# Reordering three engines' work inside the per-tile loop of an RWKV-7 chunked scan: next tile's operands, the last row of a triangular substitution, and a square

**Profile.** How to read it: one execution, slowest core, us unless ns; L and a number is a source line. 1 busy time by engine, 2 the same in 40 slices (tenths; PEclk the granted TensorE clock), 3 DMA queues, 4 the chain that set the end, 5 groups by cost and what they waited for, 6 DMA issues and landing times. The chain is left out here.

```text
span 1910.3 us, 31216 instructions; the slowest of 8 cores (1883.2 to 1910.3 us)
## 1 busy us (share of the span) xinstructions
PE 1667.8 (87%) x12733; PEld 1387.4 (73%) x12733; DVE 1152.5 (60%) x1782; ACT 701.3 (37%) x1215; POOL 536.2 (28%) x474
## 2 busy tenths in 40 slices
PE   4988899999999999996998966788888887486998
PEld 3777788887878787875777754677667775486997
DVE  7367754656575757567998705755445577744443
ACT  5224422323232323233565414344444553121333
POOL 0142444555555556540000244111111110400000
PEclk9698888899999999997999985777777887687787
DMA  6051112212121212135323234111111110219682
GB/s 210 11 145 45 45 33 50 50 34 67 41 59 40 60 48 52 49 85 123 99 45 99 78 110 128 41 31 36 36 36 22 40 42 20 56 32 288 191 270 80
DMA packets 209952, 144.54 MB, mean 76 GB/s; under 512 B 106527, under 2 KB 189599, under 8 KB 209810
## 3 DMA queue, kind: packets, MB, share of 16 engines
q1 hardware_dynamic: 202482, 125.23, 24.8%
q0 software_dynamic: 5152, 17.18, 2.9%
q10 hardware_dynamic: 2176, 0.13, 0.1%
HBM read 123.05 MB, written 19.47 MB: 75 GB/s over the span
## 5 line engine op out<-in xcount | busy, mean ns | idle before, releaser
L927 POOL TENSOR_TENSOR f_w_lo<-l_ff_w,f_w_hi 128x384 fp32r<-128x384 f32 x120 | 121.5, 1023 | 314.8 <-ACT f_w_hi L804 314.8
L109 PE MATMUL f_up<-l_x_hi,f_w_hi 128*128 128x512 f32 x372 | 150.0, 403 | 0.0
L110 PE MATMUL f_up<-l_x_lo,f_w_hi 128*128 128x512 f32 x372 | 149.3, 401 | 0.0
L111 PE MATMUL f_up<-l_x_hi,f_w_lo 128*128 128x512 f32 x372 | 149.2, 401 | 0.0
L109 PE MATMUL f_dn<-f_a_hi,f_wo_hi 128*128 128x512 f32 x320 | 129.5, 405 | 11.2 <-DVE everywhere L1122 11.2
L111 PE MATMUL f_dn<-f_a_hi,f_wo_lo 128*128 128x512 f32 x320 | 127.9, 400 | 0.0
L110 PE MATMUL f_dn<-f_a_lo,f_wo_hi 128*128 128x512 f32 x320 | 127.8, 399 | 0.0
L1122 DVE TENSOR_TENSOR everywhere<-f_dn,everywhere 128x512 f32<-128x512 f32 x176 | 113.2, 681 | 15.2 <-PE f_dn L111 14.7
L819 ACT ACTIVATE f_t<-f_up,l_taps 128x1024 f32<-128x1024 f32 x42 | 50.7, 1207 | 179.9 <-DVE f_up L1195 168.8
L804 ACT CAST f_w_hi<-l_ff_w 128x384 fp32r<-128x384 f32 x120 | 59.4, 512 | 96.8 <-PE f_dn L111 51.3
L2034 ACT ACTIVATE st_SV<-st_pc,st_onward 64x64 f32<-64x64 f32 x208 | 64.1, 308 | 77.9 <-PE st_pc L2557 75.1
(11 more groups left out here) (629 smaller groups left out, 4434.2 us busy)
## 6 DMA issues: line engine op xcount, KB each, us to landing
l_ff_w<-ffn_in SPq DMA_DIRECT2D x44, 512.0 KB, 6.8
everywhere<-ffn_in SPq DMA_DIRECT2D x16, 1024.0 KB, 12.1
l_ff_wo<-ffn_out SPq DMA_DIRECT2D x11, 1024.0 KB, 14.3
f_wo<-ffn_out SPq DMA_DIRECT2D x20, 512.0 KB, 7.9
l_ff_w<-ffn_in SPq DMA_DIRECT2D x6, 1024.0 KB, 12.0
fn_x<-fnet_fold SPq DMA_DIRECT2D x8, 512.0 KB, 6.0
fn_xr<-x_feat SPq DMA_DIRECT2D x8, 512.0 KB, 4.7
scr_h<-everywhere SPq DMA_DIRECT2D x8, 512.0 KB, 3.9
```

What stands on the lines that cost most here:

```text
L109: pe.matmul(out, whi, xhi, start=first, stop=False)
L110: pe.matmul(out, whi, xlo, start=False, stop=False)
L111: return pe.matmul(out, wlo, xhi, start=False, stop=last)
L927: pool.tensor_tensor(w_lo[:, at, :], raw[op], f32(w_hi[:, at, :]), ALU.subtract).then_inc(s_wlo, 1)
```

**Starting point.**

| what | value |
|---|---|
| time, median of 3 runs | 1911.89 us (1898.72 to 1919.36) |
| profiled execution, its time and its span | 1911.98 us, 1910.3 us |
| spans of the 8 cores | 1883.2 to 1910.3 us |
| granted clock, core 7, whole span | 0.858 |
| links of this loop, first and last start | 1256.5 and 1621.9 us |
| in 1406 to 1458 us (one body): PE, DVE, ACT, POOL busy | 45.70, 25.77, 23.77, 7.91 us |
| the same stretch: granted clock | 0.74 |
| squares' sums (L2683) on PE in two successive bodies | 1369.76 and 1420.05 us |
| median landing of the solved block's store, of its 8 reads back | 1.8 us, 2.4 us |

**Computes.**

```python
def wkv7_scan(r, w, k, v, a, bb):
    def step(state, inp):
        r_t, w_t, k_t, v_t, a_t, b_t = inp
        sa = jnp.einsum('zbhij,zbhj->zbhi', state, a_t)
        state = (state * w_t[..., None, :]
                 + sa[..., :, None] * b_t[..., None, :]
                 + v_t[..., :, None] * k_t[..., None, :])
        y_t = jnp.einsum('zbhij,zbhj->zbhi', state, r_t)
        return state, y_t
    ...
    # decay w = exp(-exp(-softplus(-(w0 + low rank)) - 0.5)), a = -kk, b = kk * a_gate,
    # kk = normalised k * k_k, k_dir = k * (1 + (a_gate - 1) * k_a)
```

**Change tried.** Three moves, in two engines' programs. On ScalarE carries 2 and 3 stand ahead of the squares of tile i+2 (and of the two copies in the first body). On VectorE `V_B` and `V_K` of tile i+1 stand directly behind `V_A`, ahead of both takings of R. Row 15 of the substitution leaves its place between operators 1 and 2 and goes into the next body, between the two takings of R (`substitute(i, 15)` in a `late` body is the last row of tile i). Row 14 stays where it was. Nothing is added or removed.

```diff
@@ scalar engine, body
                     if late:
                         take("B", pairs(BT[:, :, :]), i)
                     steps(1)
+                    steps(2, 3)
                     if early:
                         squares(t)
                         if t == 0:
                             act.wait_ge(s["rows"], 128)
                             act.copy(bias[:, :], raw_bias[:, :]).then_inc(s["set_a"], 1)
                             act.copy(rows[:, :], raw_rows[:, :]).then_inc(s["set_a"], 1)
-                    steps(2, 3)
                     if i == KT - 2:
                         own_square()
@@ vector engine, body
                     some(mid, prepare, i + 1, V_A)
+                    some(mid, prepare, i + 1, V_B)
+                    some(mid, prepare, i + 1, V_K)
                     some(late, take, "R", i, 0)
-                    some(mid, prepare, i + 1, V_B)
+                    some(late, substitute, i, range(15, 16))
                     some(late, take, "R", i, 1)
-                    some(mid, prepare, i + 1, V_K)
                     for g in range(2):
                         some(mid, take, "L", i + 1, g)
@@ vector engine, body, further down
                     some(late, operator, i, 0)
                     some(early, prepare, t, V_KA)
                     some(late, operator, i, 1)
-                    some(mid, substitute, i + 1, range(14, 16))
+                    some(mid, substitute, i + 1, range(14, 15))
                     some(late, operator, i, 2)
                     some(late, operator, i, 3)
                     if i == KT - 2:
```

**Estimate beforehand.** TensorE's in-order queue was taken to set the loop's pace. About 29 us gained in bodies 0 to 6 less 11 in the last gave 18 us, plus 2 to 3 us of clock: likeliest 1891 us, range 1873 to 1908.

**Effect.** Change in run time: -1.5%.

The changed kernel takes 1897.25 us (median of 23 executions, 1868.73 to 1982.7); the kernel before, in as many executions, 1910.55 us (1890.71 to 2000.39). The ratio is 0.985, with a 95% interval of 0.981 to 0.989: faster by 29 us, between 21 and 37.

What follows compares the result with a forecast made beforehand.

Steps and rivals of the forecast that it cites:

- the two waits named: Head of the loop body: link 0 waits 2.1 us behind row 15, link 3 waits 3.4 us for carry 2; both close.
- About 5 us earlier in a body, 25 us in bodies 1 to 5: Loop bodies 1 to 5: L products and sums of squares start about 5 us earlier, 5 x 5 = 25 us.
- 45 us of busy time: Loop body: TensorE is busy for about 45 of its 50.3 us.
- The clock may rise a little, 2 to 3 us: Loop bodies: the clock, 0.74, may rise a little with the holes gone, put at 2 to 3 us.
- M should still find the blocks with about 3 us to spare: Loop bodies: M starts 5 us earlier, inverted blocks return about 5 us later, still about 3 us ahead of M.
- the rival: SyncE's queue, giving blocks back before sending the next L, becomes every body's chain and eats the 5 us: 1923 us.
- The last body loses 10 to 12 us: Last body: tile 7's row 15 falls behind own-token work, M starts near 1580.5 instead of 1567.93; 10 to 12 us lost.
- body 6: Loop body 6, which has no squares: perhaps 3 us gained.
- body 0: Loop body 0, which has no links: 1.5 us gained.

**Why the prediction was right, and where its sum was off.**

The forecast was 1891 us, about 20 us faster; measured was a ratio of 0.985, 29 us faster. The direction and the two waits named were right. Of the sum, the clock was far too small and the waits were too large, and that these two errors nearly cancel is luck.

**Where the time came from.** The main cause is the head of each loop body (a body is one turn of the loop over the channel tiles; in it, 14 small matmuls, the links, carry the state of one tile through its chunks). TensorE runs its instructions in the written order, and it stood idle there twice: about 2 us at link 0, which waited for operators behind the last substitution row, and 3.4 us at link 3, which waited for a carry behind the squares, which waited for the next tile's operand V_K. Both waits are gone in the changed kernel, and bodies 1 to 5 fell from 50.4 to 44.6 us. In these five bodies together TensorE was idle for 13.4 us less, and it did the same work in 15.5 us less, as its granted clock rose from 0.76 to 0.85 (medians of the 8 cores).

The two parts of the change give different things. With VectorE's operands and ScalarE's carries moved and row 15 left, bodies take 46.8 us: 16.9 us of idle and 0.9 us of busy time less in five bodies. With row 15 alone moved, they take 48.2 us: 1.2 us of idle and 9.9 us of busy time less, so row 15's move gives nearly nothing but clock. The two gains, 3.6 and 2.2 us a body, add up to the 5.8 us of both.

**"About 5 us earlier in a body, 25 us in bodies 1 to 5": nearly right in size, wrong in what it is made of.** On one core (core 7) the five bodies lost 30.7 us: 15.0 us of TensorE's idle time, where 25 was forecast as waits, and 15.7 us of its busy time, with the same work. The two waits, 27.4 us on that core, did go; others came up behind them. The prediction's 45 us of busy time in a body of 50.3 us is a reading of a stretch of 52 us; the mean is 44.1 us, and the sum doesn't rest on it.

**"The clock may rise a little, 2 to 3 us": this is the step that failed.** The granted clock in these bodies rose from 0.76 to 0.85, that is, more of the body ran at 2.4 GHz and less at 1.2. It was taken as a small addition to the waits; it gave 15.7 us in five bodies. That a hole costs clock beyond its own length is shown by the old order with matmuls that nobody reads put into the holes: its bodies fell from 50.4 to 47.9 us and its clock rose to 0.85, though it did more work in the old order. The Trainium skill, TensorE: Matmul & The Clock Gate, section What's actually happening, says that "the default state is throttled, and activity releases the throttle". The filled holes agree in direction (0.76 to 0.85). But the engine's busy time alone doesn't decide it: with row 15 in its old place and the other two moves made, TensorE was busy for 19.87 of 19.90 us behind link 0's hole, at a clock of 0.50.

**"M should still find the blocks with about 3 us to spare": missed.** M is the first merge, and it needs the inverted blocks that VectorE sends through DRAM. It was taken to start 5 us earlier; the head became faster than foreseen, and M started 14.5 us after A instead of 23.3, 8.8 us earlier, while SyncE's queue was no faster. Waits of TensorE in bodies 1 to 5, core 7, of the kernel before and then of the kernel after:

```profile
PE st_pa L2485 <- DVE st_once L2279: 1.7, 4, 0.4
```

```profile
PE st_pa L2486 <- DVE st_once L2279: 7.6, 5, 2.1
PE st_pm L2541 <- DMA st_DI<-scr_solved: 2.2, 2, 1.3
...
PE st_pm L2541 <- DMA l_early<-scr_solved: 0.3, 1, 0.3
```

M waited 2.5 us in all for the inverted blocks, for which it had not waited before, and the low-rank product waited 7.6 us for VectorE's L2279, 5.9 more (L2279 makes the normalised key of the tile after the next). SyncE's side of it, core 7 after:

```profile
1377.07 5.08 SPq L1853 DMA_DIRECT2D l_early<-scr_solved  x8
1377.33 0.62 DVE L2229 TENSOR_TENSOR st_LF<-st_pg,st_upper 128x448 f32<-128x448 f32 x1 [0.78 <-PE st_pg L2505]
...
1382.19 2.09 SPq L1826 DMA_DIRECT2D everywhere<-w_rkv  x4
...
1384.32 3.86 SPq L1835 DMA_DIRECT2D scr_parts<-st_LF  x8
```

L was ready at 1377.95 and its blocks were sent from 1384.32, 6.4 us later, because the reads back and the weight loads stood first in the queue; before, they went out at 1370.12, right behind L at 1370.09. So part of the rival came true that the prediction priced at 1923 us, SyncE's queue as the chain of every body. These waits (for the blocks and for L2279) grew by 8.4 us in five bodies on this core and by 8.4 to 12.7 us on the eight; no run isolated them. They took a part of the gain and did not eat it.

**"The last body loses 10 to 12 us": right but for its size, 9.7.** From A of the last tile to the last link the kernel took 67.9 us before and 77.6 after, since the last tile's row 15 came to stand behind 16 us of own-token work on VectorE, and M waited 11.3 us for the blocks. With that one row put back the stretch is 67.9 us and the loop 383.4 instead of 391.8 us. In the whole time this wasn't resolved: ratios 0.985 and 0.986, with intervals of 0.4 to 0.5% to each side, 8 to 10 us.

**The sum, term by term, forecast and measured, in us:** bodies 1 to 5 with the clock, -27 to -28 and -29; body 6, -3 and -4.8; body 0, -1.5 and -1.2; the last body, +10 to 12 and +9.7. The loop is 25.2 us shorter, and what follows it is nearly as long (270 and 268 us).

**What each move is worth.** The operands' move alone gives the loop 21 us (417.0 to 396.0), and the carries' move adds nothing to it while row 15 stands in its old place (395.7). Row 15's move alone gives 2.9 us, as its 2.2 us a body are nearly spent in the last one; with the last tile's row left in place it gives 12.3 us (395.7 to 383.4).

**What to carry to other kernels.**

Ahead of pricing a wait on TensorE, look at the granted clock of the stretch behind it: here holes of 5.5 us in a body of 50 cost another 2.5 to 3 us as clock, and closing the shorter of the two, of 2 us, brought a part of the clock back (0.76 to 0.81) while TensorE's idle time hardly changed. In a software-pipelined loop, moving work over the body's edge also moves it behind whatever only the last body does there; write the last round's copy of the moved work separately. When an in-order queue has to give something back before it sends the next thing, moving the first later delays the second, even where the first has slack.

**What the runs showed of the hardware that was not expected.**

The clock in a body follows its head. Body 4 of the kernel before, core 7, in three stretches (stretch, length, then PE, PEld, DVE, ACT and POOL busy, granted clock, DMA share, GB/s); link 0's hole of 2.1 us lies in the first, link 3's of 3.4 us behind 1412:

```profile
1403.40:1408.20 4.80, 2.46 (x24) 1.87 (x22) 4.06 (x7) 2.29 (x6) 0.89 (x1) 1.00 0.11 28
1408.20:1412.00 3.80, 3.77 (x60) 3.42 (x60) 1.62 (x2) 1.20 (x4) 0.00 (x0) 0.52 0.25 25
...
1410.00:1430.00 20.00, 16.61 (x182) 13.41 (x182) 4.91 (x8) 10.24 (x23) 4.57 (x4) 0.50 0.24 48
```

and of the kernel after, core 7, at the head of body 4 and later in it:

```profile
1369.10:1375.70 6.60, 5.85 (x117) 4.96 (x114) 6.07 (x10) 4.69 (x14) 0.93 (x1) 1.00 0.01 4
...
1385.70:1395.70 10.00, 10.00 (x131) 7.93 (x129) 5.66 (x12) 4.41 (x13) 4.61 (x4) 0.65 0.41 82
```

The clock fell behind link 0's hole, before link 3's began, and TensorE then ran 20 us and more at 1.2 GHz (0.50), where half of the receptance product R took 1.76 us. Without the holes the head ran at 2.4 GHz (1.00), and it took 1.03 us. With row 15 alone moved, link 0's hole is gone and link 3's is 4.6 us long, and both halves of R, ahead of link 3's hole, take 1.03 us. A stretch in which TensorE had no idle time at all still had a clock of 0.65, so busy time alone doesn't tell the clock.

A VectorE operation with both operands in SBUF ran long beside GpSimd's. In the kernel before, the product of row 15 took 1.94 us at 1402.76, while a GpSimd operation of 2.23 us was under way, and 0.52 to 0.56 us where none was:

```profile
1402.07 2.23 POOL L1987 TENSOR_TENSOR st_once<-everywhere,st_once 128x896 f32<-128x896 f32 x1
```

```profile
1552.82 0.56 DVE L2243 TENSOR_TENSOR st_prod<-st_tri,st_sub 112x225 f32<-112x225 f32 x1
```

In the first case it started at 1402.76, GpSimd ended at 1404.30, and it ended at 1404.70. On the 8 cores 56 of the 64 products of row 15 began beside a GpSimd operation in the kernel before, and none in the kernel after. So about 1.4 us of link 0's hole was this collision (an estimate, 1.94 less 0.54; no run took it away alone), and row 15's new place avoids it. The Trainium skill, SBUF — State Buffer, section Who interferes with whom, says that a VectorE instruction with two SBUF inputs contends with a GpSimd instruction that reads SBUF, that the lock on the shared port pair is exclusive, and that the order of issue decides which of the two blocks; the trace agrees, as the product ended 0.40 us behind the GpSimd operation that began first. The operators, which read one operand from PSUM, took their 0.55 us under the same GpSimd operation in the kernel after (at 1368.37).

The change also made a new collision of this kind. GpSimd's operation L1968 works on the blocks of L, which SyncE now sends later. It met VectorE's scan L2276 in none of bodies 1 to 5 before and in all of them after, on all 8 cores. Core 7, the scan before, then both after:

```profile
1382.19 2.02 DVE L2276 TENSOR_TENSOR_SCAN st_once<-st_reset,st_once 128x896 f32<-128x896 f32 x1 [8.57 <-ACT st_once L2026]
```

```profile
1389.49 2.07 POOL L1968 TENSOR_TENSOR st_LF<-st_LF,st_off 128x896 f32<-128x896 f32 x1 [19.46 <-DMA scr_parts<-st_LF]
...
1389.66 3.78 DVE L2276 TENSOR_TENSOR_SCAN st_once<-st_reset,st_once 128x896 f32<-128x896 f32 x1 [8.86 <-ACT st_once L2026]
```

GpSimd began first here, and the scan took 3.78 us instead of 2.02; so it was in 15 of the 40 bodies (2.25 to 3.93 us). Where the scan began first, it kept its 2.02 us and GpSimd's operation took up to 3.51 us instead of 2.07. The scan stands ahead of L2279 on VectorE, for which TensorE waits in the kernel after; what share of that wait is the collision's, no run shows.
